# Eight weight remainders of a two-block transformer kernel move from GpSimd to VectorE

## The chip, the cores and the metric

The program runs on the 8 cores of one Trainium2 chip. Every core computes the dense part for all 256 tokens and keeps 32 tokens of its own for the last part; there is one launch and no exchange between the cores. The time is that of the slowest core in device microseconds (us).

In the profile PE is TensorE's matmuls and PEld its weight loads, DVE is VectorE, ACT is ScalarE, POOL is GpSimd, and SP is the engine whose queue issues the weight loads from HBM.

## The reference, cut to what matters

Two transformer blocks on a [256, 1024] input in fp32. The part that the change touches is the end of the first block's first layer and the beginning of its second one:

```python
def gmlp_mixer(h, w_in, ln_g, ln_b, ws, bs, w_out):
    z = h @ w_in                       # 1024 -> 3 * 2048
    u, v, g = jnp.split(z, 3, axis=-1)
    ...
    y = u * sv * jax.nn.silu(g)
    return y @ w_out                   # 2048 -> 1024: "the output weights"

h = h + gmlp_mixer(rms_norm(h, a_norm_g[i]), ...)
kv = rms_norm(h, kv_norm_g) @ w_kv + b_kv          # needs the mean square of h
h = h + swa_mixer(rms_norm(h, b_norm_g[i]), ...)   # queries and gates, same mean square
```

After that come the attention of the second layer, a second block with its own attention, and an expert layer in which each core gathers rows of two tables (`peer_u`, `peer_v`) from HBM by computed indices.

## The kernel before

**Weights.** All weights come as 128x1024 chunks, which stand in one stream in the order of use (`C_V`, `C_UG`, `C_AOUT`, `C_KV`, `C_QG` and so on are the first numbers of the stages; `C_AOUT` has 16 chunks, then two of the keys and values, then queries and gates). A ring of four places (`RING = 4`) holds a chunk as it came (`raw`), its high part rounded to fp32r (`WH`) and its remainder (`WL = raw - WH`). A product is three matmuls for each of eight 128-row pieces, high by high, high by low and low by high: 24 matmuls a chunk, in `feature_tile`.

**Who makes a chunk ready.** SP loads `raw` (`load`, line 424), once the remainder of the chunk four earlier is made. ScalarE makes `WH` (`hi`, line 553), once TensorE is done with the chunk four earlier. The remainder, `lo`, is a subtraction of 128x1024: on VectorE at line 899, or on GpSimd at line 1590 for chunk numbers in `POOL_LOW`. `low_came` makes TensorE and SP wait for whichever engine it is.

**The stage of the change.** In `aout_step(n)`, for n from 0 to 7, TensorE multiplies chunks C_AOUT+2n and +2n+1 into one output tile of 128x256. VectorE does, in this order: the remainder of chunk C_AOUT+3+2n; if it isn't GpSimd's, that of C_AOUT+4+2n; the addition of a finished tile to the residual (`x_ready`, line 1071); the two remainders of the normalised activations for the tile before (line 1058); and one row of work for the second block's modulation (`ada_tile`, lines 912 and 915). ScalarE squares each finished tile (line 654), and GpSimd adds up the squares (`add_square`, line 1645) for the mean square. The order on each engine is that of the program; each engine works its list off in order and waits by semaphores.

Before the change GpSimd has eight remainders here, those of C_AOUT+4, +6, ... +18. Six of them belong to the output weights; +16 is the key and value chunk (`C_KV`) and +18 the chunk numbered `C_QG`, two after that. The last of them comes after all the squares in GpSimd's list.

**What follows the stage.** TensorE multiplies the key and value chunk (line 1874), sums the squares over the partitions (line 1878), multiplies chunk C_KV+1 and then waits in `token_spread` (line 1778) for the root. VectorE makes the remainder of C_KV+3 (line 899), scales the sums (line 1088), negates the sinks (`minus_sink`, line 1090), waits for ScalarE's square root (line 558) and refines it (lines 929 and 920 to 923).

Of the kernel before, what the change touches and what calls it, by code (L numbers as in the profile page):

```python
# [27 lines left out]
KC = D // P  # L28
# [17 lines left out]
C_AOUT = C_UG + 2 * AG  # L46
# [3 lines left out]
C_V2 = C_BOUT + KC  # L50
# [34 lines left out]
def qg_chunk(m):  # L85
# [4 lines left out]
VB_CHUNK = C_QG + 3  # L90


POOL_LOW = frozenset([C_V2 + 7, C_V2 + 9] + [C_AOUT + 4 + 2 * n for n in range(KC)]
                     + [C_QG + 3 + 2 * m for m in range(NPAIR)])


# [25 lines left out]
def low_count(c):  # L122

    return sum((k in POOL_LOW) == (c in POOL_LOW) for k in range(c + 1))

# [20 lines left out]
def up(c, g=None, per=1):  # L146

    return c if g is None else g * per + c
# [19 lines left out]
def two_block_kernel(nc, stream, xT, vecs, cI, cB, rows, wsT, adaT, att_bias, skT, causal, peer_u, peer_v, out):  # L168
    with ExitStack() as ctx:
# [228 lines left out]
        def raw_of(c):  # L398
            return raw[:, c % RING, :]
# [4 lines left out]
        def part_of(W, c):  # L404
            return W[:, c % RING, :]

        def place_free(eng, c):
            if c >= RING:
                eng.wait_ge(chunk_done, c - RING + 1)

        def low_came(eng, c):
            if c in POOL_LOW:
                eng.wait_ge(pool_low, low_count(c))
            else:
                eng.wait_ge(l_done, low_count(c))
# [473 lines left out]
        def _(dve):  # L889
            link = Chain(dve, dve_link)  # L890

            def lo(c, g=None):

                c = up(c, g, RING)
                if c in POOL_LOW:
                    return
# [680 lines left out]
        def _(pool):  # L1577
# [9 lines left out]
            def lo(c):  # L1587
                pool.wait_ge(h_done, c + 1)
                place_free(pool, c)
                pool.tensor_tensor(part_of(WL, c), raw_of(c), part_of(WH, c).bitcast(F32),  # L1590
                                   ALU.subtract).then_inc(pool_low, 1)
# [49 lines left out]
            def add_square(k, acc, g=None):  # L1641
                pool.wait_ge(sq_ready, up(k + 2, g, 1))
                if g is not None or k >= 1:
                    pool.wait_ge(sacc_done, up(k, g, 1))
                pool.tensor_tensor(acc, acc, tmp[4][:, :], ALU.add).then_inc(sacc_done, 1)

            for n in range(KC):
                if n < KC - 1:
                    lo(C_AOUT + 4 + 2 * n)
                if n >= 1:  # L1650
                    add_square(n - 1, tmp[5][:, :])
            add_square(KC - 1, tmp[5][:, :])
            lo(C_AOUT + 2 + 2 * KC)

            def rope_cos(i, g=None):
                k = i % 2
# [33 lines left out]
            for c in range(C_V2, NSPLIT):  # L1690
                if c in POOL_LOW:
                    lo(c)
# [726 lines left out]
```

## Time and profile before

| | us |
|---|---|
| median of 3 runs | 549.93 |
| lowest and highest run | 546.09 and 558.52 |
| profiled execution: time | 549.0 |
| profiled execution: span of the slowest core | 547.2 |

The time of the profiled execution is 1.8 us above the span of its slowest core. The spans of the eight cores reach from 536.9 to 547.2 us, and the granted TensorE clock is between 0.931 and 0.941 of full speed on all of them as a mean over the span. Stretches below are in us from the start of the core's span; the stage of the change lies between 169 and 218 us.

### The profile page before, as it was taken

The numbers are of one execution on the slowest core, as the hardware profiler recorded it, in microseconds if no ns is written. First come the engines' busy times: TensorE is split into PE (matmuls) and PEld (weight loads), VectorE is DVE, ScalarE is ACT, GpSimd is POOL, SyncE is SP. The second block draws the span as 40 slices with busy tenths as digits, with TensorE's granted clock in tenths as the row PEclk, the third lists the DMA queues.
The fourth block names the chain that finished last, engine by engine and source line by source line (L and its number), as shares of the span: only waits on it lengthen the run. The fifth ranks groups of instructions, "written<-read, shape, count | busy, mean of one in ns | idle before, by whom it ended". The sixth has DMA issues, their size and how long they took to land. (4 is left out here: it accounts for less than half of the span.)

```text
span 547.2 us, 9283 instructions; the slowest of 8 cores (536.9 to 547.2 us)
## 1 busy us (share of the span) xinstructions
PE 446.4 (82%) x3520; PEld 385.4 (70%) x3520; DVE 408.6 (75%) x785; ACT 214.7 (39%) x405; POOL 247.5 (45%) x198
## 2 busy tenths in 40 slices
PE   2899999999998999998999998999988035544754
PEld 2799999999997999897988887998775001100212
DVE  2748998999977999888998786976365884543532
ACT  3674424543434656444555476665132100000001
POOL 0400096999965786742343065120000775752520
PEclk9999999999999999998999999999999657777877
DMA  7889989998897796375666376879995999999970
GB/s 197 269 276 308 287 242 311 280 261 278 233 270 240 243 296 224 120 241 184 205 215 207 104 209 253 280 233 323 333 337 201 267 308 325 333 317 338 312 291 13
DMA packets 39756, 139.03 MB, mean 254 GB/s; under 512 B 4768, under 2 KB 5920, under 8 KB 39584
## 3 DMA queue, kind: packets, MB, share of 16 engines
q1 hardware_dynamic: 23872, 82.67, 47.5%
q0 software_dynamic: 9216, 33.56, 18.6%
q10 hardware_dynamic: 6624, 22.22, 13.3%
q8 instruction: 28, 0.46, 0.3%
q14 instruction: 16, 0.13, 0.1%
HBM read 138.29 MB, written 0.13 MB: 253 GB/s over the span
## 5 line engine op out<-in xcount | busy, mean ns | idle before, releaser
L899 DVE TENSOR_TENSOR WL<-raw,WH 128x1024 fp32r<-128x1024 f32 x86 | 129.0, 1509 | 15.3 <-ACT WH L553 15.3
L553 ACT ACTIVATE WH<-raw 128x1024 fp32r<-128x1024 f32 x104 | 107.0, 1054 | 31.4 <-DMA raw<-stream 24.0
L2263 PE MATMUL ps<-v_rows,wd 128*32 128x512 f32 x128 | 53.1, 781 | 61.4 <-DMA v_rows<-peer_v,ids 38.2
L1733 PE MATMUL ps<-X,WH 128*128 128x256 f32 x528 | 97.3, 286 | 2.3 <-DVE WL L899 2.3
L1733 PEld LDWEIGHTS ps<-X,WH 128*128 128x128 f32 x528 | 82.2, 192 | 3.0 <-issue 3.0
L2263 PEld LDWEIGHTS ps<-v_rows,wd 128*32 128x32 f32 x128 | 13.5, 132 | 100.3 <-issue 86.5
L1733 PE MATMUL ps<-X,WL 128*128 128x256 f32 x264 | 74.7, 283 | 0.0
L1554 DVE CUSTOM_DVE_ANT_0 u_rows<-u_rows,ps 128x1024 f32<-128x1024 f32 x32 | 37.2, 1217 | 44.2 <-DMA u_rows<-peer_u,ids 42.9
L1696 POOL DMA_INDIRECT u_rows<-peer_u,ids x32 | 31.9, 996 | 71.9 <-DVE ids L1520 62.5
L1590 POOL TENSOR_TENSOR WL<-raw,WH 128x1024 fp32r<-128x1024 f32 x18 | 48.5, 2697 | 30.8 <-ACT WH L553 29.6
L912 DVE CUSTOM_DVE_ANT_0 ada<-ada,cb 128x1024 f32<-128x1024 f32 x40 | 53.5, 1337 | 3.6 <-DMA ada<-adaT 3.6
L1733 PEld LDWEIGHTS ps<-X,WL 128*128 128x128 f32 x264 | 50.5, 191 | 0.0
L1604 POOL TENSOR_TENSOR vs<-V,lng 128x256 f32<-128x256 f32 x16 | 27.1, 1696 | 42.2 <-DVE V L1007 42.0
L1696 POOL DMA_INDIRECT v_rows<-peer_v,ids x32 | 30.1, 940 | 30.0 <-PE ps L2263 16.9
L1733 PE MATMUL ps<-WH,X 128*128 128x256 f32 x224 | 41.3, 285 | 1.4 <-DVE WL L899 0.7
L1733 PE MATMUL ps<-X2H,WH 128*128 128x256 f32 x128 | 38.4, 300 | 1.7 <-DVE tmp L1191 1.7
L881 ACT ACTIVATE acts<-dots 128x4 f32<-128x4 f32 x8 | 1.6, 205 | 95.8 <-DVE dots L1554 60.1
L1733 PE MATMUL ps<-YH,WH 128*128 128x256 f32 x128 | 36.1, 282 | 2.7 <-DVE uR L1035 2.7
L1733 PE MATMUL ps<-X2L,WH 128*128 128x256 f32 x128 | 36.9, 288 | 0.0
L1733 PE MATMUL ps<-X2H,WL 128*128 128x256 f32 x128 | 36.8, 288 | 0.0
L1733 PEld LDWEIGHTS ps<-WH,X 128*128 128x128 f32 x224 | 35.2, 192 | 1.8 <-DVE WL L899 0.9
L1733 PE MATMUL ps<-YL,WH 128*128 128x256 f32 x128 | 36.0, 281 | 0.0
(297 smaller groups left out, 1141.4 us busy)
## 6 DMA issues: line engine op xcount, KB each, us to landing
raw<-stream SPq DMA_DIRECT2D x108, 512.0 KB, 5.7
ada<-adaT ACTq DMA_DIRECT2D x39, 512.0 KB, 5.6
side<-stream SPq DMA_DIRECT2D x16, 512.0 KB, 10.8
low_home<-stream SPq DMA_DIRECT2D x8, 512.0 KB, 13.5
ada_more<-adaT SPq DMA_DIRECT2D x8, 512.0 KB, 18.6
plain<-stream SPq DMA_DIRECT2D x4, 512.0 KB, 18.3
raw<-stream SPq DMA_DIRECT2D x4, 256.0 KB, 9.4
ws<-wsT SPq DMA_DIRECT2D x1, 1024.0 KB, 10.5
```

The lines of the kernel that those rows point to most:

```text
L553: act.activation(part_of(WH, c), raw_of(c), ACT.Copy).then_inc(h_done, 1)
L881: act.activation(acts[:, cols], dots[:, cols], ACT.Gelu).then_inc(gelu_ready, 1)
L899: dve.tensor_tensor(part_of(WL, c), raw_of(c), part_of(WH, c).bitcast(F32), ALU.subtract).then_inc(l_done, 1)
L912: dve.tensor_tensor_reduce(ada[:, n % 2, :], ada[:, n % 2, :], cb[:, :], 1.0, 0.0, ALU.mult, ALU.add, st2).then_inc(ada_sum, 1)
L1554: dve.tensor_tensor_reduce(row, row, h_rows, 1.0, 0.0, ALU.mult, ALU.add, dots[:, i:i + 1]).then_inc(dot_done, 1)
L1590: pool.tensor_tensor(part_of(WL, c), raw_of(c), part_of(WH, c).bitcast(F32), ALU.subtract).then_inc(pool_low, 1)
L1604: pool.tensor_tensor(dst, src, tiles(lng, n, g, 2).broadcast_to([P, NT, P]), ALU.mult)\
L1696: pool.indirect_dma_start(row, None, table, bass.IndirectOffsetOnAxis(ap=ids[:, i:i + 1], axis=0)).then_inc(came, 16)
L1733: mm = pe.matmul(out_ap, a(kc), b(kc), start=(first and kc == 0 and i == 0), stop=(last and kc == KC - 1 and i == 2))
L2263: mm = pe.matmul(ps[i % GROUP * OWN:(i % GROUP + 1) * OWN, 6 + b, :], wd[:, i, :], v_rows[:, i % V_RING, b * 512:(b + 1) * 512], start=(i ...
```

## The change

`POOL_LOW` loses the eight chunk numbers, and GpSimd's list loses the eight `lo` calls. VectorE's `lo` returns early only for numbers in `POOL_LOW`, so the calls that stood in its `aout_step` all along now do their work. The eight `add_square` calls stay on GpSimd. ScalarE's and SP's lists are the same.

```diff
-POOL_LOW = frozenset([C_V2 + 7, C_V2 + 9] + [C_AOUT + 4 + 2 * n for n in range(KC)]
+POOL_LOW = frozenset([C_V2 + 7, C_V2 + 9]
                      + [C_QG + 3 + 2 * m for m in range(NPAIR)])
...
             for n in range(KC):
-                if n < KC - 1:
-                    lo(C_AOUT + 4 + 2 * n)
                 if n >= 1:
                     add_square(n - 1, tmp[5][:, :])
             add_square(KC - 1, tmp[5][:, :])
-            lo(C_AOUT + 2 + 2 * KC)
```

On VectorE, at the start of the stage (line 1019 is the last work of the stage before; the names are the buffers written and read):

```order
 L915 COPY small<-small 128x1
 L1019 TENSOR_TENSOR YL<-tmp,YH 128x256 x2
-L899 TENSOR_TENSOR WL<-raw,WH 128x1024
+L899 TENSOR_TENSOR WL<-raw,WH 128x1024 x2
 L1071 TENSOR_TENSOR x<-x,ps 128x256
 L912 ISA ada,small<-ada,cb 128x1024
 L912 ISA small 128x1
 L915 COPY small<-small 128x1
-L899 TENSOR_TENSOR WL<-raw,WH 128x1024
+L899 TENSOR_TENSOR WL<-raw,WH 128x1024 x2
 L1071 TENSOR_TENSOR x<-x,ps 128x256
```

Each of the eight steps has one subtraction more, ahead of the addition to the residual. On GpSimd, the same stage before the change:

```order
L1590 TENSOR_TENSOR WL<-raw,WH 128x1024
L1645 TENSOR_TENSOR tmp<-tmp 128x256
L1590 TENSOR_TENSOR WL<-raw,WH 128x1024
L1645 TENSOR_TENSOR tmp<-tmp 128x256 x3
L1590 TENSOR_TENSOR WL<-raw,WH 128x1024
L1658 TENSOR_TENSOR t_91<-qb,cBt 128x256 x2
```

and after it, from the squares to the first remainder that GpSimd still makes:

```order
+L1645 TENSOR_TENSOR tmp<-tmp 128x256 x8
+L1655 TENSOR_TENSOR t_91<-qb,cBt 128x256 x2
+L1663 TENSOR_TENSOR ks<-t_91,tmp 128x256
+L1663 TENSOR_TENSOR qs<-t_91,tmp 128x256
 L1590 TENSOR_TENSOR WL<-raw,WH 128x1024 x2
```

The eight additions of squares now stand together, with nothing between them and the rotary embedding of the next stage.

## Rows read from the trace of the kernel before

**Rows 1.** The page: span, and the engines' busy us, share and instructions.
```profile
span 547.2 us, 9283 instructions; the slowest of 8 cores (536.9 to 547.2 us)
PE 446.4 (82%) x3520; PEld 385.4 (70%) x3520; DVE 408.6 (75%) x785; ACT 214.7 (39%) x405; POOL 247.5 (45%) x198
```

**Rows 2.** Stretches of core 0: length, busy us by engine, clock, DMA share, GB/s.
```profile
169.00:174.60 5.60, 5.60 (x48) 5.60 (x49) 4.05 (x8) 1.74 (x4) 2.64 (x3) 1.00 0.75 244
...
186.00:192.00 6.00, 6.00 (x53) 6.00 (x52) 5.97 (x8) 3.23 (x5) 4.33 (x3) 1.00 0.78 265
...
210.00:216.00 6.00, 6.00 (x52) 6.00 (x52) 5.19 (x8) 3.99 (x7) 2.90 (x3) 1.00 0.63 189
...
220.00:224.00 4.00, 3.28 (x28) 3.08 (x27) 2.50 (x9) 1.39 (x3) 0.99 (x2) 1.00 0.52 178
```

**Rows 3.** Waits of PE by releaser, 165 to 320 us, core 0: us, times, longest.
```profile
PE ps L1733 <- DVE uR L1035: 2.7, 1, 2.7
PE ps L1778 <- DVE small L923: 0.7, 1, 0.7
```

**Rows 4.** PE in order of time, core 0: first chunk of the stage, later first C_KV matmuls.
```profile
168.91 0.39 PE L1733 MATMUL ps<-YH,WH 128*128 128x256 f32 x1 [2.69 <-DVE uR L1035]
...
214.58 0.40 PE L1874 MATMUL ps<-X,WH 128*128 128x256 f32 x2
```

**Rows 5.** VectorE in order of time, core 0, one step and a step without GpSimd.
```profile
188.33 0.41 DVE L1071 TENSOR_TENSOR x<-x,ps 128x256 f32<-128x256 f32 x1
...
190.95 3.21 DVE L899 TENSOR_TENSOR WL<-raw,WH 128x1024 fp32r<-128x1024 f32 x1
194.08 0.41 DVE L1071 TENSOR_TENSOR x<-x,ps 128x256 f32<-128x256 f32 x1
...
196.69 1.23 DVE L899 TENSOR_TENSOR WL<-raw,WH 128x1024 fp32r<-128x1024 f32 x1
197.83 0.41 DVE L1071 TENSOR_TENSOR x<-x,ps 128x256 f32<-128x256 f32 x1
```

**Rows 6.** GpSimd in order of time, core 0, beside the same step and at the stage's end.
```profile
190.69 2.39 POOL L1590 TENSOR_TENSOR WL<-raw,WH 128x1024 fp32r<-128x1024 f32 x1 [1.68 <-ACT WH L553]
193.04 1.72 POOL L1645 TENSOR_TENSOR tmp<-tmp 128x256 f32<-128x256 f32 x1
...
214.73 0.74 POOL L1645 TENSOR_TENSOR tmp<-tmp 128x256 f32<-128x256 f32 x1 [2.57 <-ACT tmp L654]
216.54 1.00 POOL L1645 TENSOR_TENSOR tmp<-tmp 128x256 f32<-128x256 f32 x1 [1.06 <-ACT tmp L654]
217.50 3.41 POOL L1590 TENSOR_TENSOR WL<-raw,WH 128x1024 fp32r<-128x1024 f32 x1
```

**Rows 7.** VectorE at the root, core 0.
```profile
217.44 1.22 DVE L899 TENSOR_TENSOR WL<-raw,WH 128x1024 fp32r<-128x1024 f32 x1 [0.49 <-ACT WH L553]
218.58 0.15 DVE L1088 TENSOR_SCALAR small<-ps 128x2 f32<-128x2 f32 x1
218.65 2.30 DVE L1090 TENSOR_SCALAR minus_sink<-sinkb 128x32 f32<-128x32 f32 x1
...
221.65 0.16 DVE L923 TENSOR_TENSOR small<-small 128x2 f32<-128x2 f32 x1
```

**Rows 8.** VectorE at the root, core 2.
```profile
215.12 2.61 DVE L899 TENSOR_TENSOR WL<-raw,WH 128x1024 fp32r<-128x1024 f32 x1 [1.40 <-ACT WH L553]
217.66 0.15 DVE L1088 TENSOR_SCALAR small<-ps 128x2 f32<-128x2 f32 x1
217.72 0.16 DVE L1090 TENSOR_SCALAR minus_sink<-sinkb 128x32 f32<-128x32 f32 x1
...
218.86 0.16 DVE L923 TENSOR_TENSOR small<-small 128x2 f32<-128x2 f32 x1
```

**Rows 9.** PE at the root, core 2: its first row after the wait.
```profile
219.08 0.71 PE L1778 MATMUL ps<-idio,small 128*128 128x128 f32 x4 [1.15 <-DVE small L923]
```

**Rows 10.** Waits of PE by releaser, 160 to 240 us, core 5.
```profile
PE ps L1733 <- DVE WL L899: 1.5, 1, 1.5
```

## The prediction

> **What bounds the kernel now.** I looked first at the engines' totals [rows 1]: PE is busy for 82% of the span, more than any other engine, but a total mixes stages, so the stage itself decides. In the table by stretches [rows 2] PE and PEld are busy for the whole of the three stretches shown from 169 to 216 us, and PE is idle for 0.72 us in the one behind, from 220 to 224. VectorE is busy too, for 5.97 of 6.00 us from 186 to 192, and GpSimd for 4.33. Two engines that are both full can't be told apart by their shares. PE's list of waits tells them apart [rows 3]: on core 0 it has only two waits here that matter, 2.7 us ahead of the first chunk of the stage, for work that the change doesn't touch, and 0.7 us for line 923, which is the root behind the stage. In between PE waits for no remainder. The distance from the first chunk of the stage to the first matmul of C_KV [rows 4] gives PE's own pace: (214.58 - 168.91) / 16 = 2.854 us a chunk, 5.71 us for the two chunks of a step.
>
> VectorE keeps to the same pace: its additions to the residual follow each other by 194.08 - 188.33 = 5.75 us [rows 5], with no idle time between. So it is only just in time. The remainder that it makes at 190.95 is that of chunk 9 of the stage; it ends at 194.16, and PE begins that chunk at about 168.91 + 9 x 2.854 = 194.60, a lead of 0.4 us. But VectorE's time isn't all work. The same subtraction goes from 190.95 to 194.08, 3.13 us to the next start, where GpSimd's subtraction runs from 190.69 to 193.08, and takes 1.14 us (196.69 to 197.83) where none runs [rows 5, 6]. Some 2.0 us of it are a wait for GpSimd's subtraction to end. Five of VectorE's eight remainders in the stage look like that, three like the short one.
>
> **The change part by part.** *Removed:* eight subtractions of GpSimd, 2.39 us where nothing holds them and up to 3.41 us [rows 6]. GpSimd is not on the path between 169 and 216 us, so by themselves they save nothing. *Added:* eight subtractions on VectorE at 1.14 us each, 9.1 us. *Given back:* the five waits of 2.0 us, 10 us. A step of VectorE becomes 5.75 - 1.99 + 1.14 = 4.90 us, if GpSimd's remaining work is free.
>
> It isn't quite. GpSimd still adds one square a step. The addition takes 0.74 us alone and 1.72 us in the step shown [rows 6], a part of which is GpSimd waiting for VectorE's subtraction, which ends at 194.16. How long VectorE waits for such an addition no row shows by itself. The bounds are nothing (4.90 us a step) and the whole 1.72 us (6.62 us). I take the 0.74 us that it needs alone, the nearest row, so 5.64 us a step. That is 0.07 us under PE's 5.71, so PE keeps the pace and the stage gets no shorter: **0 us** for the stage. What hides the edit is PE's work, and the cover becomes thicker rather than thinner: the remainders of odd chunks, which now end 0.4 us ahead of their use, no longer wait 2 us. If the cover is gone, each step costs the difference, up to 6.62 - 5.71 = 0.91 us.
>
> *The new order on VectorE.* The even chunk's remainder now stands ahead of the addition to the residual. It waits for ScalarE's high part, and that for PE to leave the place and for the chunk's load; the addition, the two activation remainders and the modulation row are queued behind it. PE waits for the addition of tile n only at chunk 2n+4, the chunk whose remainder is the one just ahead. So a late load holds PE up anyway, and the addition adds at most its own 0.41 us [rows 5]. With PE's pace held it costs 0. *The loads:* SP's queue waits for each remainder before it loads into that place. Five of sixteen come about 2 us sooner and none later, so loads go out sooner; in the stage they find a DMA share of 0.63 to 0.78 in the stretches shown [rows 2]. PE waits for no load here, so 0 us, and no list on SP or ScalarE changes. *GpSimd's list:* the squares move ahead; the last is held up by ScalarE's square, not by GpSimd's remainder (1.06 us idle before it [rows 6]), so the sums over partitions come no earlier: 0 us.
>
> *The root behind the stage* is where something can be had. On core 0 GpSimd's last subtraction runs from 217.50 to 220.91 [rows 6], and the negation of the sinks, which is 128x32, takes 2.30 us beside it [rows 7] where core 2 shows 0.16 [rows 8]. Line 923, for which PE waits, begins at 221.65. Without GpSimd's subtraction it would begin 2.14 us sooner. PE has its chunk C_KV+1 to do until then, so only its wait goes, **0.7 us** [rows 3]; what is late next is PE itself. On core 2 the collision is one instruction earlier: the remainder of C_KV+3 takes 2.61 us [rows 8] instead of core 0's 1.22 [rows 7], 1.39 more, and PE waits 1.15 us [rows 9], which goes as well, with 0.24 us to spare. The other six cores show waits of 1.2 or 1.3 us there, core 2's row standing for them. Behind the root PE works on almost without a wait, so I let the gain run through to the end.
>
> Sum for the profiled execution: 549.0 us is its time, 1.8 us above the span of core 0. Core 0 would gain 0.7 us and the others 1.2. Which core is slowest isn't fixed, so I take 1.0: **548.0 us**. Against the median of 549.93 that is 1.9 us less, of which 0.9 is only the distance between the profiled run and the median. About 2%, 11 us here, is what a measurement of this kernel can tell from no change; the forecast is far inside.
>
> **The rivals.** *VectorE becomes the bound (slower).* If each addition of a square keeps VectorE waiting for its full 1.72 us, a step takes 6.62 us against PE's 5.71, and over the seven steps from the first even remainder to C_KV that is 6.4 us, less the lead of 0.4 us that there is: 549.0 + 6.0 = 555.0 us. It decides from a VectorE step of 5.71 us on, and my value of 5.64 is close to that. Against it speaks that the 1.72 us hold a wait of GpSimd's own. At 5.8 us, a little beyond the point, it would cost under 1 us, so the full price is unlikely: chance 0.10 for any visible loss of this kind.
>
> A second form of it takes VectorE's 5.97 of 6.00 busy us as work [rows 2]: then a step is 5.75 + 1.14 = 6.89 us, and seven steps cost 8.3 us, less 0.4: 556.9 us. The 3.13 against 1.14 us of one and the same subtraction [rows 5] speak against it; chance 0.02. The Trainium skill, Perfetto Trace Analysis, section Optimizing Scalar/DVE Operations, says that work may be handed from a saturated VectorE to GpSimd, though the port that the two share may spoil that; its first half would keep the kernel as it was, its second half is what the rows show.
>
> *VectorE set the pace (faster).* If PE's chunks were only stretched to VectorE's 5.75 us step, the stage would follow VectorE down to 4.90: seven steps of 0.85 us and the root's 1.0, so 549.0 - 6.0 - 1.0 = 542.0 us. PE's missing waits [rows 3] and the full PEld [rows 2] speak against it on core 0; on core 5 PE did wait 1.5 us for a remainder [rows 10], so some of it exists on a core and in an execution: chance 0.06, mostly of a small piece.
>
> *The gain is given back (no change).* The root comes sooner, but PE meets another engine later, or the gathers of the last part end when HBM lets them; 549.0 us. The spans of the cores differ by 10 us [rows 1] with the same work, which a gain of 1 us can vanish in. Chance 0.24. That the change doesn't do what it says is excluded by VectorE's order, which has the eight subtractions.
>
> **How the numbers follow.** Forecast 0.58, given back 0.24, VectorE bound 0.12 in both forms, VectorE's pace 0.06. The range runs from 542.5 us, where only the full price of the faster rival is left out, to 554.0 us, which holds the spread of undisturbed repeats (546.09 to 549.93), the given-back case and the slower rival but for its full prices. Faster by over 2% would need more than 11 us, above every price here: 0.02, for what I haven't seen; slower by over 2% likewise 0.03; within 2% 0.95.
>
> **What would show it.** In the profile after: sixteen VectorE subtractions of about 1.2 us in the stage, none of 3.2 unless beside an addition of squares; VectorE's share in the stretches below 0.97, PE's still full; the negation of the sinks at 0.16 us and the remainder of C_KV+3 at 1.2 on every core; no wait of PE for line 923; additions to the residual still 5.7 us apart. Wrong would be new waits of PE for line 899 between 175 and 216 us (VectorE bound), steps clearly under 5.7 us (VectorE had the pace), or a root that is still late because ScalarE's square root or the sums are.

## The result and the profile after

The changed kernel takes 545.38 us (median of 20 runs, 544.03 to 549.06) against 549.64 us of the kernel before beside it (20 runs, 546.09 to 560.33). The ratio is 0.9948, with a 95% interval of 0.9933 to 0.9962: 2.9 us less, 2.1 to 3.7. Six of the 20 runs of the kernel before (555.77 us and more) are slow ones, over 1.5% above its fastest, and the ratio leaves them out, so it is not that of the two medians. The forecast of 548.0 us gave the right direction, and no change by the 2% bound; the gain is about three times the 1.0 us that was forecast.

The page of the kernel after, which answers to [rows 1], is that of core 6:

```profile
span 543.3 us, 9284 instructions; the slowest of 8 cores (532.5 to 543.3 us)
PE 448.4 (83%) x3520; PEld 385.5 (71%) x3520; DVE 401.6 (74%) x793; ACT 214.5 (39%) x405; POOL 219.2 (40%) x190
```

VectorE has eight instructions more and is busy 7.0 us less (5.4 us less when core 0 is compared with core 0), because a subtraction that waits for GpSimd counts as busy too (3.21 us against 1.23 in [rows 5]). Stretches of core 6, with the columns of [rows 2]:

```profile
186.00:192.00 6.00, 6.00 (x53) 6.00 (x52) 5.97 (x12) 3.98 (x6) 1.51 (x1) 1.00 0.99 291
...
198.00:204.00 6.00, 6.00 (x53) 6.00 (x52) 5.19 (x9) 3.23 (x5) 0.73 (x1) 1.00 0.95 289
...
217.00:220.00 3.00, 3.00 (x27) 3.00 (x27) 1.12 (x8) 0.42 (x3) 0.00 (x0) 1.00 0.48 173
```

PE is as full in the stage as before. From 198 us on VectorE has room. The stretch from 217 to 220 us holds the root on this core, and PE is busy for all of it: the gap of 0.72 us that core 0 showed before is gone. VectorE in order of time on core 6 answers to [rows 5]:

```profile
183.20 2.90 DVE L899 TENSOR_TENSOR WL<-raw,WH 128x1024 fp32r<-128x1024 f32 x2
186.02 0.41 DVE L1071 TENSOR_TENSOR x<-x,ps 128x256 f32<-128x256 f32 x1
...
188.48 2.36 DVE L899 TENSOR_TENSOR WL<-raw,WH 128x1024 fp32r<-128x1024 f32 x2
190.76 0.41 DVE L1071 TENSOR_TENSOR x<-x,ps 128x256 f32<-128x256 f32 x1
...
196.18 0.42 DVE L1071 TENSOR_TENSOR x<-x,ps 128x256 f32<-128x256 f32 x1 [0.43 <-PE ps L1730]
...
201.87 0.42 DVE L1071 TENSOR_TENSOR x<-x,ps 128x256 f32<-128x256 f32 x1 [0.47 <-PE ps L1730]
```

Two remainders take 2.36 us together where nothing holds VectorE. The additions are 190.76 - 186.02 = 4.74 us apart while VectorE catches up, and 201.87 - 196.18 = 5.69 us once it has: then VectorE waits for PE. GpSimd in the same stretch, against [rows 6]:

```profile
184.24 0.78 POOL L1645 TENSOR_TENSOR tmp<-tmp 128x256 f32<-128x256 f32 x1 [4.50 <-ACT tmp L654]
189.94 1.51 POOL L1645 TENSOR_TENSOR tmp<-tmp 128x256 f32<-128x256 f32 x1 [4.92 <-ACT tmp L654]
```

The first square lies beside VectorE's pair of 2.90 us: it costs VectorE 2.90 - 2.36 = 0.54 us. The second starts beside the pair of 2.36 us and takes 1.51 us itself: there GpSimd is the one that is held. At the root, VectorE of core 6 answers to [rows 7] and [rows 8]:

```profile
215.92 1.22 DVE L899 TENSOR_TENSOR WL<-raw,WH 128x1024 fp32r<-128x1024 f32 x1 [0.65 <-ACT WH L553]
...
217.13 0.17 DVE L1090 TENSOR_SCALAR minus_sink<-sinkb 128x32 f32<-128x32 f32 x1
...
218.28 0.16 DVE L923 TENSOR_TENSOR small<-small 128x2 f32<-128x2 f32 x1
```

No core shows a wait of PE for line 923 any more ([rows 3]). PE on core 2, the sums and the first row of `token_spread`, the second of which answers to [rows 9]:

```profile
217.10 0.59 PE L1875 MATMUL ps<-ones,tmp 128*128 128x1 f32 x4
...
220.49 0.61 PE L1775 MATMUL ps<-idio,small 128*128 128x128 f32 x4
```
 From the first C_KV matmul to the matmuls of `token_spread` it was 7.3 us on core 0 and 7.6 to 7.8 on the others; it is 6.2 to 6.3 on all eight.

One thing changed that the forecast had not priced. ScalarE's waits in the stage, ahead of the high parts, on core 0 of the kernel before (total, times, longest):

```profile
ACT WH L553 <- DMA raw<-stream: 12.6, 8, 2.8
ACT WH L553 <- PE ps L1733: 3.8, 4, 1.6
```

and on core 0 of the kernel after:

```profile
ACT WH L553 <- PE ps L1730: 12.2, 10, 1.8
ACT WH L553 <- DMA raw<-stream: 3.9, 3, 1.7
```

Before, ScalarE waited for weights to land; now it waits for PE to free a place, so the weights are there ahead of time. Counted from the first C_KV matmul, core 0's last six loads of the stage go out 2.5 to 4.5 us sooner than before, those early in it 0 to 2 us sooner. Over the eight cores the wait for weights in the 43 us ahead of C_KV has a mean of 12.3 us before and 4.1 us after.

### The profile page after: what moved, and what is told of

It reads as the page before. It is cut to its first block and busy times, and to the rows that moved or that the text cites. A ratio compares the mean times of both kernels' runs of the same rounds, so it can differ in the third digit from the quotient of the medians.

```text
span 543.3 us, 9284 instructions; the slowest of 8 cores (532.5 to 543.3 us)
## 1 busy us (share of the span) xinstructions
PE 446.2 (82%) x3520; PEld 385.1 (71%) x3520; DVE 403.2 (74%) x793; ACT 215.1 (40%) x405; POOL 219.6 (40%) x190
## 5 line engine op out<-in xcount | busy, mean ns | idle before, releaser
L2260 PEld LDWEIGHTS ps<-v_rows,wd 128*32 128x32 f32 x128 | 13.6, 133 | 101.1 <-issue 88.2
L1730 PE MATMUL ps<-YH,WL 128*128 128x256 f32 x128 | 36.0, 281 | 0.0
```

What stands on the lines that cost most here:

```text
L1730: mm = pe.matmul(out_ap, a(kc), b(kc), start=(first and kc == 0 and i == 0), stop=(last and kc == KC - 1 and i == 2))
L2260: mm = pe.matmul(ps[i % GROUP * OWN:(i % GROUP + 1) * OWN, 6 + b, :], wd[:, i, :], v_rows[:, i % V_RING, b * 512:(b + 1) * 512], start=(i ...
```

## The experiments

All ratios are to the kernel before on the same chip. By "behind the attention" is meant the distance from the first output product of the attention to the first matmul of the following projection (chunk C_V2), by "the root" that of the paragraph above, and by "the stage" that from its first matmul to the first of C_KV.

**The changed kernel again**, for a second profile and time.

> The changed kernel once more, beside the three that follow. Both theories: about 0.995 of the kernel before, with no wait of TensorE for line 923 (root) or line 899 between 170 and 216 us on any core. It also gives a second profile of all eight cores, to see whether the time from the first C_KV matmul to the root is again 6.2 to 6.3 us instead of 7.4 to 7.9.

0.9939 (0.9916 to 0.9962). The root is 6.2 to 6.3 us on every core again, and no core waits for a remainder in the stage.

**The last remainder goes back** to GpSimd, behind the squares; the other seven stay on VectorE.

```diff
-POOL_LOW = frozenset([C_V2 + 7, C_V2 + 9]
+POOL_LOW = frozenset([C_V2 + 7, C_V2 + 9, C_AOUT + 2 + 2 * KC]
...
             add_square(KC - 1, tmp[5][:, :])
+            lo(C_AOUT + 2 + 2 * KC)
```

> Of the eight remainders only the last (C_AOUT+18, behind the squares) is given back to GpSimd; seven stay on VectorE. Theory A (the gain is the root behind the stage): the collision at the root is back, TensorE waits 0.7 to 1.3 us for line 923 again, and nearly all of the gain is lost: ratio to the kernel before 0.999 to 1.001. Theory B (the gain is the stage itself, where VectorE gets a lead and late loads no longer stop TensorE on the slowest core): most of the gain stays, ratio 0.996 to 0.997. If both matter, the loss against the changed kernel is about 1.4 us (0.0025) and the ratio 0.9975.

0.9974 (0.9953 to 0.9995): about half of the gain is gone. Core 0, VectorE and then GpSimd at the root:

```profile
213.17 3.37 DVE L899 TENSOR_TENSOR WL<-raw,WH 128x1024 fp32r<-128x1024 f32 x1 [0.65 <-ACT WH L553]
```

```profile
213.08 2.37 POOL L1590 TENSOR_TENSOR WL<-raw,WH 128x1024 fp32r<-128x1024 f32 x1
```

The one subtraction beside the other costs VectorE 3.37 - 1.22 = 2.15 us; PE waits 1.2 us for line 923 and the root is 7.6 us on every core. What is left of the gain, about 1.4 us (0.3 to 2.6), is not the root.

**The last remainder alone moves**; seven stay on GpSimd.

```diff
-POOL_LOW = frozenset([C_V2 + 7, C_V2 + 9] + [C_AOUT + 4 + 2 * n for n in range(KC)]
+POOL_LOW = frozenset([C_V2 + 7, C_V2 + 9] + [C_AOUT + 4 + 2 * n for n in range(KC - 1)]
...
             add_square(KC - 1, tmp[5][:, :])
-            lo(C_AOUT + 2 + 2 * KC)
```

> The opposite part alone: the kernel before with only the last remainder (C_AOUT+18) moved to VectorE, seven stay on GpSimd. Theory A: the whole gain, ratio 0.995, with the wait for line 923 gone. Theory B: ratio 0.9985 to 1.0, since VectorE is still only just in time in the stage; its one subtraction more at the stage's end may even delay the last addition by about 1 us. If both matter, 1.4 us of gain: 0.9975.

0.9987 (0.9964 to 1.0010), which is not clear of no change. The root is 6.5 to 6.8 us, so most of it comes from this one instruction, and still the time gives less than the whole change. PE waits 0.15 to 0.37 us for GpSimd's squares ahead of the sums on six of the eight cores, which it does neither in the kernel before nor in the changed one. By the middle values of the two halves the seven other remainders are worth about as much as the root; the interval of the run above (0.3 to 2.6 us) also allows nearly nothing. The stage doesn't show it: it is 45.7 to 45.9 us, before and after, on every core on which neither a wait nor the clock disturbs it.

**The kernel before again**, for a second profile.

> The kernel before, once more, for a second profile of its eight cores as a control. Both theories: time from the first C_KV matmul to the root 7.3 to 7.8 us, and TensorE waiting 0.7 to 1.3 us for line 923 on every core. What is to be seen is the attention stage, from the root to the first output product of attention: if its shortest cores are again 76.5 us (changed kernel: 75.5 to 76.1), the changed kernel gains there too; if they are 75.5 to 76, that difference was chance.

548.93 us in its one run. The root is 7.6 us on every core, and the attention is 75.9 to 76.2 us on the three shortest, so the shorter attention on some cores after was chance. Core 1 shows the stall that [rows 10] showed on core 5: PE waits 3.0 us for a remainder in the stage, which is 50.57 us long there. On that core, from engine to engine:

ScalarE:

```profile
190.62 1.06 ACT L553 ACTIVATE WH<-raw 128x1024 fp32r<-128x1024 f32 x1 [6.11 <-DMA raw<-stream]
```

GpSimd:

```profile
191.76 2.41 POOL L1590 TENSOR_TENSOR WL<-raw,WH 128x1024 fp32r<-128x1024 f32 x1 [6.02 <-ACT WH L553]
...
195.01 2.57 POOL L1590 TENSOR_TENSOR WL<-raw,WH 128x1024 fp32r<-128x1024 f32 x1
```

VectorE:

```profile
192.12 2.34 DVE L1058 SCALAR_TENSOR_TENSOR X<-x,vec,X 128x256 fp32r<-128x256 f32 x1 [2.89 <-ACT X L660]
194.37 0.96 DVE L1058 SCALAR_TENSOR_TENSOR X2L<-x,vec,X2H 128x256 fp32r<-128x256 f32 x1
195.26 3.41 DVE L912 CUSTOM_DVE_ANT_0 ada<-ada,cb 128x1024 f32<-128x1024 f32 x1
...
198.78 1.54 DVE L899 TENSOR_TENSOR WL<-raw,WH 128x1024 fp32r<-128x1024 f32 x1
```

PE:

```profile
200.38 0.38 PE L1733 MATMUL ps<-YH,WH 128*128 128x256 f32 x1 [2.99 <-DVE WL L899]
```

The chunk lands 6.1 us late for ScalarE; ScalarE's activation parts are queued behind it; VectorE gets to its own three instructions late and is held in each by a GpSimd instruction (2.34, 0.96 and 3.41 us where they take 0.48, 0.47 and 1.21 alone); its remainder is 3 us late for PE. So on this core the stall begins with a late load and grows by the collisions. Behind the wait the granted clock is 0.72 from 201 to 207 us, which adds to the stage's length.

**Is it the collision itself that costs?** The changed kernel, with a subtraction of the same shape given back to GpSimd in each step, on other data (`V`), which nothing uses.

```diff
             for n in range(KC):
+                if n < KC - 1:
+                    pool.wait_ge(h_done, C_AOUT + 5 + 2 * n)
+                    if n:
+                        pool.wait_ge(acc_clear, n + 1)
+                    pool.tensor_tensor(V[:, 0, 0:CW], V[:, 0, CW:2 * CW], V[:, 1, 0:CW], ALU.subtract).then_inc(acc_clear, 1)
...
```

> The changed kernel, with seven subtractions of the same size on GpSimd at the places where its remainders were, on data that nobody reads afterwards; nothing waits for them but the squares behind them. It prices the collision by itself. If each keeps VectorE waiting about 2 us (one blocked subtraction a step), a VectorE step is 4.90 + 2.0 = 6.9 us against TensorE's 5.71, and the stage grows by 6 to 8 us: ratio to the kernel before 1.006 to 1.010, with waits of TensorE for line 899 in the stage. If VectorE's long subtractions were its own cost and not a wait for GpSimd, the time stays that of the changed kernel, 0.994.

1.0154 (1.0115 to 1.0192), more than expected. On core 0, VectorE and then GpSimd:

```profile
190.33 0.42 DVE L1071 TENSOR_TENSOR x<-x,ps 128x256 f32<-128x256 f32 x1
190.66 2.69 DVE L1058 SCALAR_TENSOR_TENSOR X<-x,vec,X 128x256 fp32r<-128x256 f32 x1
193.28 0.95 DVE L1058 SCALAR_TENSOR_TENSOR X2L<-x,vec,X2H 128x256 fp32r<-128x256 f32 x1
...
197.77 0.42 DVE L1071 TENSOR_TENSOR x<-x,ps 128x256 f32<-128x256 f32 x1
```

```profile
190.68 2.40 POOL L1652 TENSOR_TENSOR V<-V 128x1024 f32<-128x1024 f32 x1 [4.17 <-ACT WH L553]
```

A step of VectorE is 197.77 - 190.33 = 7.44 us and sets the pace; PE waits 8.0 us for line 899, in six times. This is the rival "VectorE becomes the bound", made on purpose. The Trainium skill, SBUF — State Buffer, section SBUF: two separate sides, calls the port pair that the two engines share an exclusive lock, held for a whole instruction, on which the other engine fully blocks; 2.69 us against 0.48 of one instruction agrees.

**Rows of the modulation cut short**, in the kernel before and after. The attention stage is 75.5 to 80.5 us from core to core, by waits of VectorE for the second block's modulation rows, and could have hidden or faked a difference. Both kernels leave out most of that load (16 of 1024 columns come for 13 rows), so their modulation is not the reference's.

```diff
-                    act.dma_start(ada[:, n % 2, :], adaT[n]).then_inc(ada_in[n % 2], 16)
+                    w = D if n < 27 else 16
+                    act.dma_start(ada[:, n % 2, 0:w], adaT[n][:, 0:w]).then_inc(ada_in[n % 2], 16)
```

> The kernel before, but the 13 loads of modulation rows that ScalarE issues in the attention stage bring only the first 16 of 1024 columns (the rest of each row is what stood there, so the modulation is not the reference's). They land sooner, so VectorE should not wait for them. Theory C (in the attention stage VectorE's wait for these loads sets TensorE's pace, and what the changed kernel gains there is a sooner landing): the stage shrinks from 76.5 us or more to 75.5 us or less, ratio 0.997 to 0.998. If it keeps 76.5 us, the loads have nothing to do with it.

> The changed kernel with the same shortened loads (modulation not the reference's). Theory C: the attention stage is as long as in the kernel before with shortened loads, within 0.2 us, and the two kernels differ by the root alone: 1.4 us, ratios apart by 0.0025. If the changed kernel gains in the attention stage by something else than these loads, it stays 0.5 to 0.8 us shorter there, and the ratios are 0.004 or more apart.

0.9972 (0.9949 to 0.9995) and 0.9926 (0.9901 to 0.9951). The attention is now 75.5 to 75.7 us on all cores of both, so the change does next to nothing to it (0.1 us); its spread is the landing of those rows. With the spread gone the two kernels still stand 2.5 us apart, with intervals that just touch. Core 3 of the first one waited 2.0 us for remainders in the stage, after loads of weights that ScalarE waited 4.5 and 4.6 us for.

**Rows of the modulation earlier.** If those waits are worth something, working two rows in one step might win it.

```diff
-                if 0 < m < 7:
+                for _ in range((0 < m < 7) + (0 < m < 9)):
                     ada_tile()
...
-                if 0 < m < 9:
-                    ada_tile()
```

> The changed kernel with VectorE's order in the attention stage altered: the two modulation rows of each step stand together behind the softmax input and the gate, instead of one there and one at the step's end. The row that now waits for its load is then no longer the one ahead of the next softmax input, and both loads have most of a step to land. Theory C (the waits for these loads set TensorE's pace there): the stage is 75.5 us or less on cores without a clock drop, as in the kernels with shortened loads, and the ratio 0.001 to 0.003 below that of the changed kernel. If not, the ratio is that of the changed kernel, 0.994 to 0.995, or worse where two rows in a row (2.7 us) hold up the work behind them.

> The changed kernel on the same chip as the run with the rows together, for a direct comparison: ratio to the kernel before 0.993 to 0.996, 6.2 to 6.3 us from the first C_KV matmul to the root on every core, and no wait of TensorE for a remainder in the stage of the change.

1.0406 (1.0376 to 1.0437), with an attention of 98.9 to 102.4 us, and 0.9965 (0.9945 to 0.9986) for the changed kernel beside it, by its middle value a little above the 0.993 to 0.996 that was expected. VectorE and PE on core 0 of the first, in the attention:

```profile
DVE ada L912 <- DMA ada<-adaT: 18.8, 6, 4.9
```

```profile
PE ps L1888 <- POOL qs L1661: 11.4, 6, 3.6
```

ScalarE issues the second row's load only within the same step, so VectorE waits for its landing, the rotation behind it comes late, and PE with it. It is no improvement.

**A place in GpSimd's list.** Behind the attention all eight cores are at 30.7 us in the kernel before and at 30.4 to 30.5 after, far from the change. GpSimd adds squares there; on core 0 before:

```profile
319.16 1.01 POOL L1689 TENSOR_TENSOR tmp<-tmp 128x256 f32<-128x256 f32 x1 [2.02 <-issue]
320.63 10.98 POOL L1689 TENSOR_TENSOR tmp<-tmp 128x256 f32<-128x256 f32 x9 [0.46 <-POOL tmp L1689]
```

After:

```profile
317.07 12.14 POOL L1686 TENSOR_TENSOR tmp<-tmp 128x256 f32<-128x256 f32 x10 [2.01 <-issue]
```

In the run with only the last remainder moved:

```profile
309.89 1.91 POOL L1688 TENSOR_TENSOR tmp<-tmp 128x256 f32<-128x256 f32 x2 [2.02 <-issue]
312.25 16.61 POOL L1688 TENSOR_TENSOR tmp<-tmp 128x256 f32<-128x256 f32 x14 [0.45 <-ACT tmp L760]
```

An idle time of about 0.46 us lies behind the first addition, behind none, and behind the second (where the row names ScalarE as what ended it). Theory: it belongs to a place in GpSimd's list, and the change only moved the list. Test: the kernel before, with one wait written seven times.

```diff
-            pool.wait_ge(yl_ready, AG)
+            for _ in range(7):
+                pool.wait_ge(yl_ready, AG)
```

> The kernel before with six more waits in GpSimd's list, ahead of the stage, on a semaphore that has long reached its value; they do nothing but move every later instruction of GpSimd further down its list. Behind attention, all kernels with the complete list show GpSimd idle for 0.46 us between its first and second addition of squares, and the stretch from the first output product of attention to the next product takes 30.7 us; with the last remainder taken out of the list the idle time stands one addition later, and the stretch takes 30.4. Theory D (the idle time belongs to a place in the list, not to the work): here it stands ahead of the additions or is hidden, and the stretch takes 30.3 to 30.4 us with all eight remainders still on GpSimd. Rival: the 0.3 us come from the collisions themselves; then 30.7 us and the idle time stay. The root is as in the kernel before, 7.6 us.

```profile
312.11 18.24 POOL L1690 TENSOR_TENSOR tmp<-tmp 128x256 f32<-128x256 f32 x16 [2.02 <-issue]
```

The idle time is gone on core 0, and all eight cores are at 30.4 to 30.5 us. Six waits that wait for nothing bring 0.3 us there, as the change did. Its one run (546.09 us, 543.68 before) is no measure of so little. Its core 2 waited 1.5 us for a remainder in the stage, after a load that ScalarE waited 4.8 us for.

**Is it the loads' lead?** The changed kernel, with seven of its weight loads held back by one remainder (below), and then fourteen (the same without the step of 2).

```diff
                     low_came(sp, c - RING)
+                    if c - RING in range(C_AOUT + 4, C_AOUT + 18, 2):
+                        low_came(sp, c - RING + 1)
```

> The changed kernel, with one thing more: in the stage SP loads into the place of an even chunk (C_AOUT+4 to C_AOUT+16) only after the remainder of the next chunk is made too, so that seven of the loads go out some 3 us later than in the changed kernel. Nothing else moves: VectorE keeps all the remainders, GpSimd has none. Theory L (the stalls on single cores in the kernel before come from weight chunks that arrive late, and the change gives its loads a lead): ScalarE's wait for loads of the weights in the stage returns from the changed kernel's mean of about 3 us a core to 10 us or more, PE waits for a remainder on one to three of the eight cores, and the time against the kernel before is 0.9965 to 0.9980, only the root and the additions behind the attention being left of the gain (about -1.65 us). Theory C (the stalls come from GpSimd's own 2.4 us subtraction and its collision with VectorE): ScalarE's wait may grow, but PE waits for no remainder on any core, and the time stays at 0.9940 to 0.9960.

> As the run before, but all fourteen loads from the place of C_AOUT+4 on wait for the remainder of the next chunk, so that odd chunks are late too, by some 2 us each. Theory L: ScalarE's wait for loads grows beyond 15 us a core, PE waits for remainders on most cores, by 1 to 6 us in all, and the time is 1.000 to 1.012 of the kernel before: the lead of the loads was the margin that the change won. Theory C: PE waits for at most a remainder here and there, and the time stays under 0.997. In both the root keeps its 6.2 us and the additions behind the attention theirs.

1.0059 (1.0032 to 1.0086) and 1.0052 (1.0032 to 1.0073): the late loads turn the gain into a loss. ScalarE's wait for weights has a mean of 16.4 and 15.3 us a core. They overshoot the kernel before: counted from the first C_KV matmul, the seven loads held back in the first run go out 2.5 to 5.4 us later than there. But PE waits for no remainder in the stage on any of the 16 cores, as theory C had it and theory L had not, and the root is 9.0 to 13.6 us on seven cores of the first (7.3 on core 4). Neither theory had that place, and both missed the time. Core 2 of the first, on ScalarE:

```profile
213.21 1.06 ACT L555 ACTIVATE WH<-raw 128x1024 fp32r<-128x1024 f32 x1 [3.46 <-DMA raw<-stream]
```

on VectorE:

```profile
214.30 1.23 DVE L901 TENSOR_TENSOR WL<-raw,WH 128x1024 fp32r<-128x1024 f32 x1 [2.87 <-ACT WH L555]
215.44 0.41 DVE L1073 TENSOR_TENSOR x<-x,ps 128x256 f32<-128x256 f32 x1
215.77 0.68 DVE L1060 SCALAR_TENSOR_TENSOR X<-x,vec,X 128x256 fp32r<-128x256 f32 x1
```

on PE:

```profile
216.51 0.50 PE L1873 MATMUL ps<-X,WH 128*128 128x256 f32 x2 [3.42 <-DVE X L1060]
```

and in the stretches from there on:

```profile
216.51:219.00 2.49, 2.26 (x10) 1.76 (x10) 2.04 (x4) 2.47 (x4) 1.05 (x1) 0.68 0.71 239
219.00:225.00 6.00, 6.00 (x32) 6.00 (x33) 1.39 (x8) 0.56 (x2) 0.00 (x0) 0.56 0.27 87
```

The even remainder now stands ahead of the residual's addition on VectorE. It waited for its late chunk, the addition and the activations waited behind it, and PE waited 3.4 us for them at its first C_KV matmuls. Then the granted clock is 0.68 and 0.56, and PE does 32 matmuls in 6 us where it does 53 at 1.00. By the medians of the eight cores the root is 12.0 us against 6.3, 5.7 us or 1.0%, about the 1.1% that lies between this run's ratio and the change's.

## Why the prediction was near, and where it was not

- **PE sets the pace, the stage costs 0 us:** right. The stage is 45.66 to 45.68 us on all cores after and 45.66 to 45.80 on seven of the eight before; on core 0 before the first C_KV matmul comes after 45.67 us [rows 4]. VectorE's additions are 5.69 us apart and it waits for PE. Where no stall disturbs a core, both rivals that made VectorE the pace are out.
- **A square costs VectorE 0.74 us a step:** 0.54 us where one holds VectorE's pair; the bound of 1.72 us was far off, and the rival built on it needs GpSimd's large subtraction back to appear. VectorE's step while it catches up is 4.74 us, and 5.27 us where it holds the 0.54 us; 5.64 was forecast, so the cover is thicker than the 0.07 us a step that the forecast left.
- **The root, 1.0 us:** the place and the mechanism are right, the size is not. It is 1.0 us on core 0 instead of 0.7, and about 1.35 us on the others instead of 1.2. On core 2 before, the sums began 4.72 us ahead of the matmuls of [rows 9] (214.36 to 219.08), and after it is 220.49 - 217.10 = 3.39 us: 1.33 us for a wait that the trace gives as 1.15. In the rows matmuls lie 0.12 us apart and are 0.28 us long, so a wait that is counted from the end of the last one leaves out some 0.16 us in which the next would have started.
- **The loads, 0 us:** the reading under this term was short. I had five of sixteen loads come about 2 us sooner; on core 0 it is 14 of 15, by 0.7 to 4.5 us, and ScalarE's wait for weights fell from 12.3 to 4.1 us a core. What this lead is worth in time no run shows by itself: the runs with late loads hold them back further than the kernel before does, and what they pay for is the new order on VectorE. That term I had priced at 0.41 us at most, with PE's pace held; with late loads it costs PE waits of 1.7 to 3.6 us on seven of eight cores, because the first C_KV matmuls need the activations that stand behind the remainder, and the clock on top.
- **The stall of core 5** [rows 10]: I gave it to the rival "VectorE set the pace" at 0.06, and PE does wait there for a remainder of VectorE. In the five profiles with seven or eight of the remainders on GpSimd, 5 of 40 records of a core show it, by 0.3 to 3.0 us; in the six with those seven on VectorE, the loads not held back and no subtraction added on GpSimd, none of 48. On the core followed above it starts from a late load, and the others have ScalarE waits for a load of 3.3 to 4.8 us ahead of theirs (cores without a stall show up to 3.9 us). But a late load alone doesn't make it: with the loads held back in the changed kernel, ScalarE waits up to 5.8 us for one, and no core shows it. On the core followed above GpSimd's instructions held VectorE for 2.34 + 0.96 + 3.41 - 0.48 - 0.47 - 1.21 = 4.55 us, more than the 2.99 us that PE waited; that the stall needs both is argued from this, not shown by a run of its own.
- **Nothing elsewhere:** missed by 0.3 us, the place in GpSimd's list.

The sum that the runs support: the root 1.35 us and the additions behind the attention 0.3 us, on nearly every core, make 1.65 of the 2.9 us (2.1 to 3.7). The stalls that no longer happen do not fill the other 1.2 us. The time is that of the slowest core, and in only one of the five executions did a stall fall on it: in the second profile of the kernel before, core 1 with 547.1 us stands 1.4 us above the next. Spread over the five that is an estimate of 0.3 us an execution. Nor is the gain that of one core in eight: over the runs of the ratios the mean span of the eight cores is 2.7 us shorter in the changed kernel's second run and 2.0 us in its third. So some 0.95 us (0.15 to 1.75) has no place that the runs show.

## What to carry to other kernels

An instruction moved off a full engine also moves what waits for it: ask which transfer its end releases, and read the wait for that transfer on the engine that takes it in, not only the waits of the bounding engine. A wait that one core has and the others lack is a row to follow to its start; what it is worth shows only when one asks how often it falls on the slowest core. An order that costs nothing while loads are early has a price of its own when they are late.

## What was not expected of the hardware

- GpSimd's 0.46 us of idle time between two equal additions moved with the number of instructions ahead of it in its list, and vanished with six waits added that were already met.
- A VectorE instruction of 128x256 (line 1058) took 2.69 us instead of 0.48 when GpSimd's subtraction of 128x1024 ran beside it; the modulation row went from 1.21 to 3.41 us.
- A wait of PE of 2 to 3.5 us can cost more than itself: in the run with late loads the granted clock was 0.56 of 2.4 GHz in the 6 us from 219 us on, a mix of the two levels 1.2 and 2.4 GHz. In the changed kernel with the rows cut short, core 5 shows the same behind its 2.60 us wait ahead of the stage: 0.72 in the stretch from 166 to 172 us, with matmuls 0.21 us apart instead of 0.12, and a stage of 47.62 us. It doesn't always: core 0 before had a wait of 2.69 us at the same place [rows 4], a granted clock of 1.00 behind it [rows 2] and a stage of 45.67 us.
